# Inverse roots in a ten-phase transformer kernel: Sqrt on ScalarE and a reciprocal on VectorE in place of Ln and Exp on ScalarE

**Profiler page.** How to read it: one execution, slowest core, us unless ns; L and a number is a source line. 1 busy time by engine, 2 the same in 40 slices (tenths; PEclk the granted TensorE clock), 3 DMA queues, 4 the chain that set the end, 5 groups by cost and what they waited for, 6 DMA issues and landing times. The chain is left out here.

```text
span 1833.6 us, 30207 instructions
## 1 busy us (share of the span) xinstructions
PE 1673.1 (91%) x10188; PEld 1448.8 (79%) x10188; DVE 1273.2 (69%) x2018; ACT 988.9 (54%) x1530; POOL 531.1 (29%) x511
## 2 busy tenths in 40 slices
PE   5896899999976999999999476999999999799999
PEld 5785799888856999888888335888888888568888
DVE  5675677756776777667757877777577765757763
ACT  5455466545563666466644344665376535446652
POOL 3040433310312334134410003443144411434430
PEclk9998899999997999999999658999999999789999
DMA  6330355654311456555654202556555654225563
GB/s 229 104 116 24 100 181 185 219 169 139 104 58 57 163 185 204 184 177 188 209 186 133 86 1 86 178 185 215 164 181 185 209 180 149 69 92 184 186 217 102
DMA packets 70793, 274.12 MB, mean 150 GB/s; under 512 B 7872, under 2 KB 9024, under 8 KB 70592
## 3 DMA queue, kind: packets, MB, share of 16 engines
q1 hardware_dynamic: 70272, 271.04, 45.9%
q0 software_dynamic: 448, 2.13, 0.3%
HBM read 272.09 MB, written 1.05 MB: 149 GB/s over the span
## 5 line engine op out<-in xcount | busy, mean ns | idle before, releaser
L761 DVE TENSOR_TENSOR wl<-raw,wh 128x1024 fp32r<-128x1024 f32 (+1 forms) x474 | 626.6, 1322 | 104.7 <-ACT wh L507 98.1
L507 ACT ACTIVATE wh<-raw 128x1024 fp32r<-128x1024 f32 (+1 forms) x474 | 529.2, 1118 | 211.9 <-PE gb L1170 125.2
L1166 PE MATMUL gb<-hx,wh 128*128 128x512 f32 x1540 | 554.0, 399 | 0.0
L1167 PE MATMUL gb<-hx,wl 128*128 128x256 f32 x1540 | 432.3, 281 | 0.0
L1166 PE MATMUL gb<-gux,wh 128*128 128x512 f32 x960 | 341.1, 394 | 0.0
L1166 PEld LDWEIGHTS gb<-hx,wh 128*128 128x128 f32 x1540 | 289.8, 188 | 60.7
L1153 PE MATMUL gb<-hx,wh 128*128 128x256 f32 x1008 | 299.2, 297 | 24.8 <-DVE wl L761 17.4
L1167 PEld LDWEIGHTS gb<-hx,wl 128*128 128x128 f32 x1540 | 291.0, 189 | 7.9
L1154 PE MATMUL gb<-hx,wh 128*128 128x256 f32 x1008 | 288.7, 286 | 0.0
L1155 PE MATMUL gb<-hx,wl 128*128 128x256 f32 x1008 | 288.2, 286 | 0.0
L1167 PE MATMUL gb<-gux,wl 128*128 128x256 f32 x960 | 268.1, 279 | 0.0
(11 more groups left out here) (213 smaller groups left out, 2140.7 us busy)
## 6 DMA issues: line engine op xcount, KB each, us to landing
raw<-in_wa SPq DMA_DIRECT2D x378, 512.0 KB, 3.5
raw<-in_wb SPq DMA_DIRECT2D x96, 704.0 KB, 4.1
x<-in_x SPq DMA_DIRECT2D x1, 1024.0 KB, 5.0
out_x<-x SPq DMA_DIRECT2D x8, 128.0 KB, 3.2
row<-in_row POOLq DMA_DIRECT2D x1, 836.0 KB, 10.6
tab<-in_bias SPq DMA_DIRECT2D x3, 256.0 KB, 4.6
con<-in_const POOLq DMA_DIRECT2D x1, 544.0 KB, 7.7
tab<-in_bias SPq DMA_DIRECT2D x1, 512.0 KB, 5.2
```

Source lines behind the costliest of these rows:

```text
L507: nc.scalar.activation(wh[:, slot, 0:nt * P], raw[:, slot, 0:nt * P], ACT.Copy).then_inc(s_hi, 1)
L761: nc.vector.tensor_tensor(wl[:, slot, 0:nt * P], raw[:, slot, 0:nt * P], wh[:, slot, 0:nt * P].bitcast(f32), ALU.subtract).then_inc(s_lo, 1)
L1166: nc.tensor.matmul(bank[:, :], a, both(k), start=start and k == 0, stop=False)
L1167: nc.tensor.matmul(bank[:, 0:SEQ], b, high(k), start=False, stop=False)
```

**Starting point.**

- median of 3 runs: 1836.35 us (1835.33 to 1843.5)
- the profiled execution: 1835.33 us, span 1833.6 us
- TensorE (PE) busy: 1673.1 us, 91%
- VectorE (DVE) busy: 1273.2 us, 69%
- ScalarE (ACT) busy: 988.9 us, 54%
- GpSimd (POOL) busy: 531.1 us, 29%
- granted TensorE clock, mean: 0.948
- DMA: 149 GB/s over the span

**Reference program.**

```python
def rms_norm(x, gain):
    xf = x.astype(jnp.float32)
    y = xf * lax.rsqrt(jnp.mean(xf * xf, axis=-1, keepdims=True) + EPS)
    return (y * gain.astype(jnp.float32)).astype(x.dtype)
...
    for l in range(DEPTH):                       # first block
        h = rms_norm(x, attn_norm[l])
        ...
        aq = apply_axial_rope(rms_norm(a_q.reshape(bsz, seq, A_HEADS, A_HEAD_DIM), a_q_norm[l]), cos, sin)
        ak = apply_axial_rope(rms_norm(a_k.reshape(bsz, seq, A_KV_HEADS, A_HEAD_DIM), a_k_norm[l]), cos, sin)
        ...
        x = x + mix @ w_out[l].astype(x.dtype)
        hf = rms_norm(x, ffn_norm[l]) @ w_up[l].astype(x.dtype)
        ...
        x = x + (jax.nn.gelu(gate, approximate=False) * val) @ w_down[l].astype(x.dtype)
...
    for layer in range(DEPTH):                   # second block
        x = x + 0.5 * swiglu(rms_norm_2(x, g[0]), ...)
        x = x + even_mixer(...) if layer % 2 == 0 else x + odd_mixer(...)
        x = x + 0.5 * swiglu(rms_norm_2(x, g[2]), ...)
```

**Patch.** Each inverse root that ScalarE made with Ln and Exp (exp of -0.5 times the logarithm) is now a Sqrt on ScalarE and a reciprocal in place on VectorE. This holds for the ten phase norms, the nineteen groups of queries and keys, the layer norm and the two output norms. The semaphore that counted the Ln now counts the Sqrt, and it also frees MISC for TensorE; VectorE waits for it, and for its own reciprocal, before it goes on. In the phase norms the reciprocal raises the semaphore for `rstd`, for which GpSimd waits too.

```diff
             def norm(n):                                  # ScalarE
                 act.wait_ge(s_ss, n + 1)
-                nc.scalar.activation(rstd[:, :], MISC[:, 0:SEQ], ACT.Ln, bias=eps[:, 0:1], scale=1.0 / D).then_inc(s_lg, 1)
-                act.wait_ge(s_lg, n + 1)
-                nc.scalar.activation(rstd[:, :], rstd[:, :], ACT.Exp, scale=-0.5).then_inc(s_rs, 1)
+                nc.scalar.activation(rstd[:, :], MISC[:, 0:SEQ], ACT.Sqrt, bias=eps[:, 0:1], scale=1.0 / D).then_inc(s_sd, 1)
...
                     act.wait_ge(m["qk_sums"], g + 1)
-                    nc.scalar.activation(sq[:, 0:w], MISC[:, 0:w], ACT.Ln, bias=eps[:, 0:1], scale=1.0 / d).then_inc(m["qk_log"], 1)
-                    act.wait_ge(m["qk_log"], g + 1)
-                    nc.scalar.activation(sq[:, 0:w], sq[:, 0:w], ACT.Exp, scale=-0.5).then_inc(m["qk_rsd"], 1)
+                    nc.scalar.activation(sq[:, 0:w], MISC[:, 0:w], ACT.Sqrt, bias=eps[:, 0:1], scale=1.0 / d).then_inc(m["qk_sd"], 1)
...
                     act.wait_ge(m["stats"], 1)
-                    nc.scalar.activation(small[:, 64:80], small[:, 48:64], ACT.Ln, bias=eps[:, 0:1]).then_inc(m["stats_log"], 1)
-                    act.wait_ge(m["stats_log"], 1)
-                    nc.scalar.activation(small[:, 64:80], small[:, 64:80], ACT.Exp, scale=-0.5).then_inc(m["stats_rsd"], 1)
+                    nc.scalar.activation(small[:, 64:80], small[:, 48:64], ACT.Sqrt, bias=eps[:, 0:1]).then_inc(m["stats_sd"], 1)
...
                     act.wait_ge(m["ln_sum"], 2)
-                    nc.scalar.activation(rstd[:, :], MISC[:, 0:SEQ], ACT.Ln, bias=eps[:, 0:1], scale=1.0 / 512).then_inc(m["ln_log"], 1)
-                    act.wait_ge(m["ln_log"], 1)
-                    nc.scalar.activation(rstd[:, :], rstd[:, :], ACT.Exp, scale=-0.5).then_inc(m["ln_rsd"], 1)
+                    nc.scalar.activation(rstd[:, :], MISC[:, 0:SEQ], ACT.Sqrt, bias=eps[:, 0:1], scale=1.0 / 512).then_inc(m["ln_sd"], 1)
...
             def norm(n):                                  # VectorE
+                dve.wait_ge(s_sd, n + 1)
+                nc.vector.reciprocal(rstd[:, :], rstd[:, :]).then_inc(s_rs, 1)
                 dve.wait_ge(s_rs, n + 1)
 
             def head_norm(m, g, kind, l):
                 c, gains, _ = qk_groups(kind, l)[g]
-                dve.wait_ge(m["qk_rsd"], g + 1)
+                dve.wait_ge(m["qk_sd"], g + 1)
+                w = len(gains) * SEQ
+                link(nc.vector.reciprocal(sq[:, 0:w], sq[:, 0:w]))
                 for k, (name, at0) in enumerate(gains):
...
-                dve.wait_ge(m["ln_rsd"], 1)
+                dve.wait_ge(m["ln_sd"], 1)
+                link(nc.vector.reciprocal(rstd[:, :], rstd[:, :]))
...
-                dve.wait_ge(m["stats_rsd"], 1)
+                dve.wait_ge(m["stats_sd"], 1)
+                link(nc.vector.reciprocal(small[:, 64:80], small[:, 64:80]))
...
                 if what == "sum":                         # TensorE
                     w = len(qk_groups(kind, l)[g][1]) * SEQ
                     pe.wait_ge(m["qk_squared"], g + 1)
-                    take_misc(m["qk_log"], g + 1)
+                    take_misc(m["qk_sd"], g + 1)
```

More of the change, by code:

```diff
@@ L218, in build_program @@
         s_gu, s_guh, s_gul = sem("hidden_ready"), sem("hidden_hi_ready"), sem("hidden_lo_ready")
-        s_acc, s_ss, s_lg = sem("squares_summed"), sem("x_sum_ready"), sem("x_log_ready")
+        s_acc, s_ss, s_sd = sem("squares_summed"), sem("x_sum_ready"), sem("x_sd_ready")
         s_hh, s_hl, s_rs = sem("h_hi_ready"), sem("h_lo_ready"), sem("rstd_ready")
@@ L224, in build_program @@
         s_eps, s_ini, s_inie = sem("eps_set"), sem("start_values"), sem("start_exps")
-        NAMES = ("qk_squared qk_sums qk_log qk_rsd qk_normed rotated roped v_transposed v_tokens scores maxima exps "
+        NAMES = ("qk_squared qk_sums qk_sd qk_normed rotated roped v_transposed v_tokens scores maxima exps "
                  "probs probs_turned probsT attn_out attn_copied mix_psum mix_sbuf mix_hi mix_lo").split()
         OWN = {"mix1": ("gate_sigs gates_ready k_packed level_scores diag_copied level_copied totals q_up k_up stats "
-                        "stats_log stats_rsd c_copied").split(),
-               "even": "sigmoids ln_operand ln_sum ln_log ln_rsd ln_out ln_sig".split(), "odd": ["pooled"]}
+                        "stats_sd c_copied").split(),
+               "even": "sigmoids ln_operand ln_sum ln_sd ln_out ln_sig".split(), "odd": ["pooled"]}
         M = {n: {w: sem(f"{k}{l}_{w}") for w in NAMES + OWN[k]}
@@ L1349, in do @@
                     nc.tensor.matmul(MISC[:, 0:SEQ], ones, acc[:, :], start=True, stop=True).then_inc(m["ln_sum"], 1)
-                    take_misc(m["ln_log"], 1)
+                    take_misc(m["ln_sd"], 1)
                     nc.tensor.matmul(MISC[:, 0:SEQ], ones, acc[:, :], start=True, stop=True).then_inc(m["ln_sum"], 1)
@@ L1359, in mixer @@
                 m, nin = M[n], IN_UNITS[kind]
-                reader[0] = (s_lg, n + 1)
+                reader[0] = (s_sd, n + 1)
                 for u in range(nin + 1):
```

**Outcome.** The kernel now needs 1.3% more time.

The kernel became slower: 1863.62 us (median of 4 runs, 1861.94 to 1864.97) against 1836.45 us, a ratio of 1.0131 with a 95% interval of 1.0113 to 1.0149. The profiled executions span 1863.2 us and 1833.6 us. All executions on record of the changed kernel, 13, took 1859.2 to 1864.97 us, and 24 further ones of the kernel before 1830.51 to 1848.47 us.

A forecast was written before the change was run, and what follows sets the result against it. With TensorE busy 91%, only chains it waits for were taken to move the end. Groups' 9.8 us plus 6 us elsewhere made 16 us; less a third for other waits and returning loads, about 10.5 us: 1826 us, between 1814 and 1847.

The forecast's parts named there:

- the price of the wide reciprocal: VectorE in the query and key groups: a 512-column reciprocal costs no more per element than a two-operand op, 0.69 us.
- the sign: Query and key groups: each of 18 wide groups 1.22 us shorter; chance 0.55 for a kernel faster by over 0.5%.
- five gains of 1.2 us: Two output norms, layer norm and first chunks of two mixers: about 1.2 us each, 6 us on the path.
- The count of groups on the path: Mixers: about eight of nineteen groups, two late ones per first-kind mixer, the rest in even and odd mixers, 9.8 us.
- waits for squares: In and around the mixers: TensorE waits 20.1 us for squares GpSimd makes after VectorE has normalised the previous group.
- the returning table loads would be hidden: Before the next softmax: the exponential set's load should be hidden, as ScalarE mostly waits there for VectorE's maxima.
- every group keeps its first load: ScalarE's inverse roots: the first table load stays; only the second, 1.283 us, and the Exp, 0.631 us, go.
- the mixers and the slack: The waits that count lie in and around the mixers; in feed-forward phases four PSUM banks give slack, nothing changes.
- the strongest way to the other side: VectorE's reciprocal at several cycles per element: 4 us at 512 columns, 2 us lost per group, about 1850 us; slower 0.21.

**Why the prediction was wrong.**

The main cause: VectorE's reciprocal of 512 columns takes 3.35 us, where the Exp and the table load that it replaced took 1.914 us together, and it stands in the chain of each group of queries and keys. With that reciprocal replaced by a multiply of 0.423 us (which leaves out the inverse), and all else of the change kept, the kernel took 1826.18 us instead of 1863.62 us. With only the groups taken back to Ln and Exp it took 1835.75 us, as before the change (1836.45 us). With a reciprocal of 1.44 us added to each group of the kernel before it took 1854.11 us. That this operation is the cause is shown; how its cost divides between the groups' longer chain and the other work that VectorE does later is not.

- *The step that failed: the price of the wide reciprocal.* The prediction saw a reciprocal of 4 columns take 170 ns, as long as a tensor_scalar of that width, took it to cost no more per element, and put 0.69 us at 512 columns, the time of a two-operand product. The term measured 3.350 us. Two operations that take the same time at 4 columns need not share a slope, since almost all of that time is the start. The reciprocal's runs give a start of 153 ns and 6.25 ns per column, so at 4 columns the slope is 25 of 178 ns (170 measured). The kernel before had the reciprocal at 2 and at 4 columns, 163 and 170 ns: 3.5 ns per column, against at most 1.3 ns per column for the two-operand product (686 ns at 512). An estimate from these two, 156 + 512 x 3.5 = 1950 ns, would already have taken away the gain of a group. But single runs at 2 columns lie between 158 and 167 ns, so 7 ns could warn and could not give the price. The Trainium skill, "VectorE: DVE Perf Modes", section "First, the fixed hardware budget", says that Reciprocal runs as an iterative divide with a repeat count of 8. What one repeat costs no run here shows; in the trace the reciprocal took 3350 ns at 512 columns where the two-operand product took 686 ns.
- *With that term measured, the sign turns.* A wide group gets 3.350 - 1.283 - 0.631 = 1.44 us longer, where 1.22 us shorter was forecast. With a multiply of 0.423 us in its place the kernel took 1826.18 us, so this price alone accounts for the wrong sign. That this is almost the forecast of 1826 us is partly luck: the multiply is shorter than the 0.69 us forecast, and three of the five gains of 1.2 us that the prediction saw outside the groups (the layer norm and the first chunks of two mixers) could not come, as at 256 columns the reciprocal took 1.753 us for a load and an Exp of 1.283 + 0.419 us. TensorE's wait for the layer norm's output stayed at 9.1 us.
- *The count of groups on the path, about eight of nineteen, was too low for more work on VectorE.* Taking 54 us of reciprocal time away gave back 37 us, 0.69 us for each us, as much as 13 of the 19 groups. Adding 27.4 us of it to the kernel before cost 17 us, as much as 12. A shorter chain paid less, an estimate: with the multiply in the reciprocal's place a wide group is 1.49 us shorter than with Ln and Exp, 28.2 us in all, and the kernel gained 10.3 us on the kernel before, as much as seven groups. The difference fits VectorE's order, though no run tests it alone: VectorE evicts TensorE's units, splits the next weights and serves the scan in one order with the reciprocals, and TensorE's longest wait for a scan product rose from 1.3 to 3.6 us.
- *A wait was read too narrowly.* The prediction put TensorE's 20.1 us of waits for squares down to the group that VectorE had normalised before. Only one of the eight, of 8.5 us in the even mixer, followed such a group; ahead of the other long ones GpSimd had waited for a unit that VectorE evicted from the projection. And of the 30.1 us that the four mixers grew, 22.7 us lie in the first-kind ones, where the prediction counted four groups of twelve.
- *The clock was left out.* Of these 30.1 us, 16.8 us are TensorE busy longer on the same products: the mean granted clock of the first-kind mixers, between the levels of 1.2 and 2.4 GHz, fell from 0.91 and 0.92 to 0.89 and 0.88. With a reciprocal added to each group of the kernel before it was 0.86 and 0.87 there. The clock also moves from run to run. With only the norms changed the first mixer had 0.87 and took 202.1 us against 0.91 and 198.2 us, while the whole kernel took the same time as before. So this split holds for the two profiled executions only. Across executions the kernel before ran at mean clocks of 0.938 to 0.951, in 1848.47 to 1830.51 us, and the changed kernel at 0.938 to 0.944. At 0.944 two executions before took 1840.16 and 1840.62 us and one of the changed kernel 1859.61 us. By this estimate some 19 of the 27 us remain at a like clock, and the rest goes with a lower one.
- *That the returning table loads would be hidden was half right.* Six of the sixteen loads of the exponential table stand behind the wait for the maxima, in the late groups of the first-kind mixers, each 1.283 us ahead of an exponential. But with the table brought back right after the Sqrt the kernel took 1866.03 us, no better, so this step didn't decide. That every group keeps its first load was off too: 11 loads stand in front of the 19 groups' Sqrt. The Trainium skill, "ScalarE: Activation LUTs", section "Table sets: the hidden batching unit", says that exp and sqrt lie in different sets, so that each change between them needs a load; the trace agrees where groups and softmax alternate, with 16 loads in front of softmax exponentials and 11 in front of the groups' Sqrt. It also says that ln followed by exp needs one load. The kernel before differs, with 19 loads for Ln and 19 for Exp in the groups, and the measurement decides.
- *Right: the mixers and the slack.* The whole difference lies in the four mixers. Each feed-forward phase kept its length to 0.1 us, although its norm got a reciprocal too, an even trade at 256 columns (1.753 us for 1.283 + 0.419 us). The wait for the output norms, with 16 columns, shrank from 20.1 to 17.6 us, as their shorter chain promised.
- *Right in kind: the strongest way to the other side.* It was a reciprocal of several cycles per element, priced at 4 us for 512 columns and 1850 us in all. That is the case that came true. Its time was still nearly 14 us too low although 3.35 us was measured and not 4, with more on the path than the eight groups and a lower clock in the first-kind mixers.

**What to carry to other kernels.**

Price an operation at a large size from its own rows at two sizes, a start and a slope, and not from another operation that happens to cost the same at a tiny size. Where the rows at hand are both tiny, the price stays open until a wider one is measured. On VectorE a reciprocal is cheap on statistics of a few columns and dear on whole tiles: at 512 columns it cost more than a table load and an Exp on ScalarE together. Work moved from an engine that others wait for onto one that also orders the rest of the chain is paid for there, and a lower TensorE clock can add to the bill.

**What the runs showed of the hardware that was not expected.**

VectorE's fp32 reciprocal took 162 ns at 2 columns, 253 at 16, 1440 at 206, 1753 at 256 and 3350 at 512; a tensor_scalar multiply took 423 ns at 512. A table load on ScalarE sometimes ran ahead of the engine's wait, where it is hidden, and sometimes behind it: in the even mixer of the changed kernel a load at 1074.01 us was followed by 8.60 us of idle time, while in a first-kind mixer 4.50 us of idle time came before the load at 554.93 us.
